# GpSimd makes both parts of every weight chunk, the rounded copy and the rest; ScalarE makes none

## The chip, the cores and the metric

One core of a Trainium2 chip runs the program. A core has a TensorE (matrix products into eight PSUM banks), a VectorE (DVE in the profile), a ScalarE (ACT), a GpSimd (POOL) and a SyncE (SP), which here only issues DMAs. The metric is the device time of one execution in microseconds.

## The reference

Two transformer blocks in a row on one sequence of S = 512 tokens of D = 1024 numbers, all float32.

```python
# first block, x: 512 x 1024, mem: 256 x 1024
h = rmsnorm(x, g_mix);  z = h @ w_in            # q, k, v, gates of all three branches
y_sb = stick_breaking_attention(q, k, v)        # 8 heads of 128
qk   = silu(causal_conv4(ml_q | ml_k))          # 4 taps along the tokens, 2048 columns
y_ml = rmsnorm_by_head(mlstm(qk, v, i, f)) * sigmoid(ml_o)      # 4 heads of 256
kv   = rmsnorm(mem, g_mem) @ w_mem_kv
y_x  = cross_attention(rmsnorm(x_q), rmsnorm(mem_k), mem_v)     # 4 heads of 256
mixed = sum(sigmoid(gate_b) * (y_b @ w_b) for b in (sb, ml, x))
x = x + mixed @ w_out
x = x + square(relu(rmsnorm(x, g_mlp) @ w_ff1)) @ w_ff2         # 4096 wide

# second block, ctx: 256 x 1024, c: a vector that modulates
sh1, sc1, g1, sh2, sc2, g2 = split(silu(c) @ w_mod + b_mod)
proj = ada_norm(x, sh1, sc1) @ w_in
ys = pool_mixer, fourier_mixer, hyena_mixer (two long convolutions by spectra),
     neighbourhood_attention (8 x 64 grid, and the context's keys and values)
x = x + g1 * (sum(sigmoid(gates_b) * (y_b @ w_branch_b)) @ w_out)
u, g = split(ada_norm(x, sh2, sc2) @ ffn_w_up)                  # 2816 wide each
x = x + g2 * ((silu(conv3(g)) * u) @ ffn_w_down)
return rmsnorm(x, final_g)
```

## The kernel before

**The stream.** All the weights come from HBM as one stream of 408 chunks of 128 x 1024 float32 (512 KB each). A chunk is as a rule one column tile of a weight matrix, all 1024 rows of it, so eight blocks of 128 x 128. A plan fixes the order once; each chunk has a name and goes to slot c % 4. A slot has three tiles of 128 x 1024: `raw` (as loaded), `whi` (the chunk rounded to the short format that TensorE multiplies at full rate) and `wlo` (what rounding left out, raw - whi). Activations are kept in the same two parts. TensorE adds three products for each block: whi with the high part, whi with the low part, wlo with the high part.

**Who makes the parts.** SyncE loads chunk c (`load_chunks`, L195) once the rest of chunk c - 4 is made. ScalarE makes `whi` (`split_high`, L209, the activation at L214): it waits for the load and until TensorE has used chunk c - 4. GpSimd makes `wlo` (`split_low`, L217, the tensor_tensor at L220) as soon as `whi` is there; it has no other work. TensorE waits for `wlo` and then uses the chunk.

**Order.** Each engine's program is written out by hand as one queue of instructions, with waits on counting semaphores (`Signal`). ScalarE's calls of `split_high` therefore stand at some 50 places between its other work (copies from PSUM, exponents, sigmoids, squares), and an instruction behind a call waits until the calls before it are through. GpSimd's queue is a single loop over 408 chunks.

**Units of TensorE.** `tile_unit` (L240 to L242) makes one chunk into one bank, 24 matmuls of 512 columns. `group_unit` (L258 to L260) takes the first four chunks behind a norm together, block by block, because the norm's parts come one after another; so it needs its fourth chunk early. `rows_unit` (L276 to L278) makes values with the tokens on the partitions. L1159 to L1161 are the second layers of the two MLPs.

**Stages, in order, with the names that the rows use.**
- The first norm: `mix_sq` (square L291, product L318), `hlo` L333. Queries, keys, values of the first attention, then its eight heads (`sb_sp` L535).
- The gated projections, then the mLSTM's inputs: for 16 chunks VectorE runs a convolution of four taps, `ml_acc` (a tensor_scalar at L689 and three scalar_tensor_tensor at L692), with the product of its SiLU at L700. TensorE then meets the mLSTM's heads (first wait at L707).
- `ml_out`: per head VectorE scales four pieces `ml_hst` (L822), TensorE turns them (L797), VectorE makes `ml_row` L829 and `ml_ylo` L834.
- Cross attention: the memory's norm (`mem_sq` L291), keys and values for 256 tokens (`x_memhi`, `x_memlo`), four heads with the probabilities `x_p` (L1040; TensorE's turn of them at L981).
- `w_out`, the context's keys and values (`ctx_sq`, `vctx` L1111), the MLP.
- The second block's projections; then the grid attention (`na_p` L1799, heads of 64) beside the two rounds of the Hyena filters: products of spectra `hy_yc` (L1682, L1686), `hy_ys` (the same helper), their high parts by ScalarE (`hy_ych` L1659, `hy_ysh` L1664), the low parts `hy_ycl` L1702 and `hy_ysl` L1709, and TensorE's products back at L1540 to L1542.
- The merge with four gates, `w_out_2`, and the last block: 22 pairs of chunks, for each pair a convolution of three taps `gacc` (L2024, L2027), its SiLU's product (L2030), `gu` L2035 and `ffn_lo` L2038 on VectorE. A last norm ends the program.

Of the kernel before, what the change touches and what calls it, by code (L numbers as in the profile page):

```python
# [12 lines left out]
KT = D // P  # L13
# [11 lines left out]
GATES2 = 4  # L25
# [95 lines left out]
def program(nc, t):  # L121
# [309 lines left out]
    def start_act(q):  # L431
        for k in range(KT):
            q.wait_ge(*got[f"x{k // 2}"].at("in"))
            norm_mix.square(q, k)
        norm_mix.root(q)
        split_high(q, LEAD)
        for k in range(KT):
            norm_mix.high(q, k, hhi)
            if k == 0:
                split_high(q)  # L440
        setup_act(q)
        split_high(q, 3)
        for i in range(KT):
            b = slot_bank("sbq", i)
            if i >= 4:
                split_high(q)
            q.wait_ge(*used.at("sbq", i))
            q.wait_ge(*norm_dve.at("mix", "lo", KT - 1))
            q.e.activation(sb_q[:, i, :], bank[b][:], ACT.Copy, scale=SB_HD ** -0.5).then_inc(*sb_act.up("q", i))
            take(sb_act, "sbq", i)  # L450
        for i in range(KT):
            split_high(q)
# [42 lines left out]
    def sb_head_act(q, h):  # L495
        e = q.e
        if h:
            q.wait_ge(*sb_dve.at("masked", h - 1))
        for c in range(TT):
            q.wait_ge(*sb_pe.at("z", h, c))  # L500
            e.activation(tmp[:, span(c)], bank[4 + c][:, 0:S - P * c], ACT.Abs).then_inc(*sb_act.up("abs", h, c))
        q.wait_ge(*sb_act.at("abs", h, TT - 1))
        e.activation(tmp[:], tmp[:], ACT.Exp, scale=-1.0).then_inc(*sb_act.up("exp", h))
        q.wait_ge(*sb_act.at("exp", h))
        e.activation(tmp[:], tmp[:], ACT.Ln, bias=1.0).then_inc(*sb_act.up("ln", h))
        split_high(q)
# [3 lines left out]
        split_high(q)  # L510
# [41 lines left out]
    def gated_act(q, name, gate_raw, bias_at, sigs, beside=None):  # L552
        for u in range(KT):
            if u >= 2:
                q.wait_ge(*gate_dve.at(name, "mult", u - 2))
            q.e.activation(sigs[u % 2][:], gate_raw[:, u, :], ACT.Sigmoid, bias=col("b_gate", bias_at + u)).then_inc(*gate_act.up(name, u))
            split_high(q)
            if beside and u:
                beside(q, u - 1)
# [57 lines left out]
    def ml_in_act(q):  # L617
        e = q.e
        split_high(q, 2)
# [13 lines left out]
        for half in range(2):  # L633
            split_high(q, 4)
# [5 lines left out]
        for i in range(2 * KT):  # L640
            p = i % 2
            split_high(q)
# [86 lines left out]
    def ml_head_act(q, h):  # L729
# [12 lines left out]
        split_high(q)  # L742
# [13 lines left out]
        split_high(q, 3)  # L756
# [44 lines left out]
    def ml_out_act(q):  # L801
        q.wait_ge(*ml_act.at("square", ML_HEADS - 1, TT - 1))
        q.e.activation(ssq, ssq, ACT.Sqrt, bias=epsc, scale=1.0 / ML_HD).then_inc(*ml_act.up("root"))
        for h in range(ML_HEADS):
            if h % 2 == 0:
                split_high(q, 4)
# [77 lines left out]
    def x_in_act(q):  # L884
        e = q.e
        for h in range(X_HEADS):
            for k in range(2):
                b = x_query_bank(h, k)
                split_high(q)
# [10 lines left out]
            split_high(q, 2)  # L900
# [9 lines left out]
        split_high(q)  # L910
        for k in range(KT):
            norm_mem.high(q, k, memhi)
        split_high(q, 3)
        for i in range(KT):
            if i >= 4:
                split_high(q)
# [4 lines left out]
        for half in range(2):  # L921
            for n in range(4):
                split_high(q)
# [71 lines left out]
    def x_head_act(q, h):  # L995
# [8 lines left out]
        split_high(q)  # L1004
# [10 lines left out]
        split_high(q, 2)  # L1015
# [3 lines left out]
        split_high(q)  # L1019
# [61 lines left out]
    def out_act(q):  # L1081
        split_high(q)
        mix_high(q, KT - 1)
        split_high(q, 3)
        for i in range(KT):
            if i >= 4:
                split_high(q)
# [13 lines left out]
        split_high(q)  # L1101
        split_high(q)
        for b in range(2):
# [3 lines left out]
            split_high(q)  # L1107
        split_high(q)
# [84 lines left out]
    def mlp_act(q):  # L1193
        e = q.e
        for half in range(2):
            if half == 0:
                split_high(q, 3)
            for u in range(HALF):
                i, p = HALF * half + u, u % 2
                if half or u >= 4:  # L1200
                    split_high(q)
# [8 lines left out]
            for g in range(2):  # L1210
                split_high(q, HALF // 2)
# [252 lines left out]
    def proj_act(q):  # L1464
        e, filters = q.e, filters_act(q)
        norm_tokens.root(q)
        split_high(q)
# [3 lines left out]
        split_high(q, 3)  # L1471
        for i in range(14):
            if i >= 3:
                next(filters, None)
            if i >= 4:
                split_high(q)
# [12 lines left out]
        split_high(q, 2)  # L1489
# [4 lines left out]
        split_high(q, 4)  # L1494
# [69 lines left out]
    def fnet_act(q):  # L1564
# [4 lines left out]
        split_high(q, 4)  # L1569
# [67 lines left out]
    def hyena_act(q, o):  # L1637
# [9 lines left out]
        for part, dst in (("cos", zc), ("sin", zs)):  # L1647
# [7 lines left out]
            split_high(q, 2)  # L1655
# [6 lines left out]
        split_high(q, 2)  # L1662
# [3 lines left out]
        for n in range(2):  # L1666
            yield
            split_high(q)
            if n == 0:
                yield  # L1670
# [227 lines left out]
    def merge_act(q):  # L1898
# [8 lines left out]
        for u in range(KT):  # L1907
            for b in range(GATES2):
                split_high(q, 2 if b == GATES2 - 1 else 1)
# [6 lines left out]
            if u == KT - 1:  # L1916
                split_high(q)
            q.wait_ge(*mg_dve.at("merged", u))
            e.activation(mghi[:, u, :], mg[:], ACT.Copy).then_inc(*mg_act.up("hi", u))
        split_high(q, 3)  # L1920
        for i in range(KT):
            if i >= 4:
                split_high(q)
# [55 lines left out]
    def ffn_act(q):  # L1979
        e = q.e  # L1980
        norm_ffn.root(q)
        split_high(q)
# [3 lines left out]
        split_high(q, 3)  # L1986
        for i in range(FFN_TILES):
            p = i % 2
            if i >= 2:
                split_high(q)  # L1990
# [9 lines left out]
            if i >= 2:  # L2000
                split_high(q)
            q.wait_ge(*v_dve.at("u", i))
            e.activation(fhi[:, i, :], gu[:], ACT.Copy).then_inc(*v_act.up("hi", i))
        for g in range(2):
            split_high(q, FFN_TILES // 2)
# [68 lines left out]
    def scalar_program(q):  # L2074
# [20 lines left out]
        assert at_chunk["hi"] == TOTAL  # L2095
# [31 lines left out]
    def pool_program(q):  # L2127
        split_low(q)
# [279 lines left out]
```

## Time and profile before

| | |
|---|---|
| time, median of 3 runs | 2425.56 us (2425.03 to 2426.66) |
| the profiled execution | 2425.49 us, span 2423.5 us |
| mean granted clock of TensorE | 0.967 of full speed |
| HBM read | 225.06 MB |

The time is the device's for the whole execution; the span goes from the first to the last instruction in the trace. Busy times of the engines, the costliest groups of instructions and the chain of waits stand in the rows below. Two of the page's lines of tenths (forty slices of the span, 60.6 us each, 9 is 90% or more) show how even the work is:

```
PE   6999999989789899999999988977699998999997
PEclk8999999999889899999999998998999999999999
```

TensorE's clock is below nine tenths in the slices in which TensorE has idled, at the start, in slices 11, 12 and 14 (the mLSTM, then the memory's norm), and in 28 and 31.

### The profile page before, as it was taken

How to read it: one execution, taken by the hardware profiler on the slowest of the kernel's cores; microseconds unless marked ns; L12 is line 12 of the kernel's file. 1: busy time of each engine (PE TensorE's matmuls, PEld its weight loads, DVE VectorE, ACT ScalarE, POOL GpSimd, SP SyncE). 2: the span in 40 equal slices, each digit the busy share in tenths (PEclk: the TensorE clock that was granted, in tenths of full speed). 3: DMA queues.
4: the chain of work that ended last, by engine and by line, in shares of the span. 5: the costliest groups of instructions: out<-in, count | busy, mean ns of one | idle time of the engine just before them, and what ended most of it. 6: DMA issues, size and time to landing. Idle time of an engine off the chain costs nothing.

```text
span 2423.5 us, 24419 instructions
## 1 busy us (share of the span) xinstructions
PE 2256.3 (93%) x10216; PEld 1813.6 (75%) x10216; DVE 815.4 (34%) x1108; ACT 895.1 (37%) x1288; POOL 991.3 (41%) x412
## 2 busy tenths in 40 slices
PE   6999999989789899999999988977699998999997
PEld 4877778777567777778888865865588886788886
DVE  3013322492430343533012036365632233633201
ACT  4236553344434444344224232333332223433321
POOL 3434444443445554344444422431334432444441
PEclk8999999999889899999999998998999999999999
DMA  4322233232324433323223221231223322323331
GB/s 148 101 87 87 93 99 96 88 95 79 96 78 148 124 120 96 130 86 114 96 96 96 96 79 65 74 136 35 68 90 96 96 78 70 105 96 96 105 96 44
DMA packets 61987, 228.75 MB, mean 94 GB/s; under 512 B 6996, under 2 KB 7380, under 8 KB 61366
## 3 DMA queue, kind: packets, MB, share of 16 engines
q1 hardware_dynamic: 61878, 227.19, 29.3%
q8 instruction: 81, 1.33, 0.2%
q14 instruction: 28, 0.23, 0.0%
HBM read 225.06 MB, written 2.10 MB: 94 GB/s over the span
## 4 chain that ended last, share of the span: by engine, by line
PE 85%; DVE 9%; ACT 4%; issue 1%; DMA 0%; POOL 0%; DVEq 0%; ACTq 0%
PE bank L240 15%; PE bank L241 15%; PE bank L242 15%; PE bank L1159 4%; PE bank L1161 4%; PE bank L1160 4%; DVE ml_acc L692 2%; PE bank L258 2%; PE bank L259 2%; PE bank L260 2%; PE bank L276 2%; PE bank L278 2%; PE bank L277 2%; PE bank L299 2%; PE bank L481 1%
## 5 line engine op out<-in xcount | busy, mean ns | idle before, releaser
L220 POOL TENSOR_TENSOR wlo<-raw,whi 128x1024 fp32r<-128x1024 f32 x408 | 991.1, 2437 | 1397.7 <-ACT whi L214 1397.5
L214 ACT ACTIVATE whi<-raw 128x1024 fp32r<-128x1024 f32 x408 | 426.0, 1054 | 513.1 <-PE bank L1161 205.4
L240 PE MATMUL bank<-hhi,whi 128*128 128x512 f32 x1440 | 569.7, 396 | 4.6 <-DVE gu L2035 2.0
L241 PE MATMUL bank<-hlo,whi 128*128 128x512 f32 x1440 | 564.0, 392 | 0.0
L242 PE MATMUL bank<-hhi,wlo 128*128 128x512 f32 x1440 | 563.8, 392 | 0.0
L240 PEld LDWEIGHTS bank<-hhi,whi 128*128 128x128 f32 x1440 | 272.7, 189 | 65.4 <-issue 7.9
L242 PEld LDWEIGHTS bank<-hhi,wlo 128*128 128x128 f32 x1440 | 272.4, 189 | 57.6
L241 PEld LDWEIGHTS bank<-hlo,whi 128*128 128x128 f32 x1440 | 272.6, 189 | 57.4 <-issue 1.5
L1159 PE MATMUL bank<-ff_uhi,whi 128*128 128x512 f32 x256 | 100.0, 391 | 0.0
L1160 PE MATMUL bank<-ff_ulo,whi 128*128 128x512 f32 x256 | 99.6, 389 | 0.0
L1161 PE MATMUL bank<-ff_uhi,wlo 128*128 128x512 f32 x256 | 99.6, 389 | 0.0
L258 PE MATMUL bank<-hhi,whi 128*128 128x512 f32 x128 | 53.4, 418 | 27.3 <-DVE hlo L335 13.1
L1159 PE MATMUL bank<-ffn_hi,whi 128*128 128x512 f32 x176 | 68.9, 391 | 0.0
L1160 PE MATMUL bank<-ffn_lo,whi 128*128 128x512 f32 x176 | 68.5, 389 | 0.0
L1161 PE MATMUL bank<-ffn_hi,wlo 128*128 128x512 f32 x176 | 68.5, 389 | 0.0
L1234 DVE TENSOR_TENSOR resid<-bank,resid 128x512 f32<-128x512 f32 x16 | 11.1, 692 | 162.4 <-PE bank L1161 162.4
L692 DVE SCALAR_TENSOR_TENSOR ml_acc<-ml_pad,cols,ml_acc 128x512 f32<-128x512 f32 x48 | 64.5, 1343 | 1.7
L1954 DVE SCALAR_TENSOR_TENSOR resid<-bank,mod,resid 128x512 f32<-128x512 f32 x16 | 12.0, 751 | 156.0 <-PE bank L1161 115.8
L276 PE MATMUL bank<-whi,hhi 128*128 128x512 f32 (+1 forms) x160 | 59.1, 369 | 3.1 <-ACT ml_i L625 1.5
L278 PE MATMUL bank<-wlo,hhi 128*128 128x512 f32 (+1 forms) x160 | 58.9, 368 | 0.0
L277 PE MATMUL bank<-whi,hlo 128*128 128x512 f32 (+1 forms) x160 | 58.9, 368 | 0.0
L1914 ACT ACTIVATE gate<-bank 128x512 f32<-128x512 f32 x32 | 19.1, 598 | 106.9 <-PE bank L242 106.9
(460 smaller groups left out, 3576.3 us busy)
## 6 DMA issues: line engine op xcount, KB each, us to landing
raw<-in_stream_dram SPq DMA_DIRECT2D x408, 512.0 KB, 3.5
x<-in_xT_dram SPq DMA_DIRECT2D x4, 512.0 KB, 5.2
resid<-in_xT_dram SPq DMA_DIRECT2D x1, 2048.0 KB, 7.7
out_dram<-result SPq DMA_DIRECT2D x4, 512.0 KB, 2.7
na_bias<-in_rpb_dram SPq DMA_DIRECT2D x1, 1792.0 KB, 7.4
x_mem<-in_memT_dram SPq DMA_DIRECT2D x1, 1024.0 KB, 4.9
ctx<-in_ctxT_dram SPq DMA_DIRECT2D x1, 1024.0 KB, 9.8
consts<-in_consts_dram SPq DMA_DIRECT2D x1, 704.0 KB, 10.8
```

Source lines behind the costliest of these rows:

```text
L214: q.e.activation(whi[c % SLOTS][:], raw[c % SLOTS][:], ACT.Copy).then_inc(*hi_made.up(*NAMES[c]))
L220: q.e.tensor_tensor(wlo[c % SLOTS][:], raw[c % SLOTS][:], whi[c % SLOTS][:].bitcast(F32), ALU.subtract).then_inc(*lo_made.up(*NAMES[c]))
L240: e.matmul(out, wh[:, w], hi[:, k, 0:cols], start=(k == 0), stop=False)
L241: e.matmul(out, wh[:, w], lo[:, k, 0:cols], start=False, stop=False)
L242: i = e.matmul(out, wl[:, w], hi[:, k, 0:cols], start=False, stop=(k == KT - 1))
L276: e.matmul(out, hi[:, k, tok], wh[:, w], start=(k == 0), stop=False)
L277: e.matmul(out, lo[:, k, tok], wh[:, w], start=False, stop=False)
L278: i = e.matmul(out, hi[:, k, tok], wl[:, w], start=False, stop=(k == KT - 1))
L692: e.scalar_tensor_tensor(acc[p][:], pad[p][:, tap:tap + S], col("conv_w", i + 16 * tap), acc[p][:], ALU.mult, ALU.add).then_inc(*ml_dve.up ...
L1159: e.matmul(bank[b][:], wh[:, w], hi[:, k, :], start=(k == 0), stop=False)
L1160: e.matmul(bank[b][:], wh[:, w], lo[:, k, :], start=False, stop=False)
L1161: i = e.matmul(bank[b][:], wl[:, w], hi[:, k, :], start=False, stop=(k == nk - 1))
```

## The change

`split_high` and `split_low` become one function, `split`, which is the whole program of GpSimd. For every chunk it waits for the load and for the use of the chunk four before, makes the rounded copy with a tensor_copy, waits for that copy's own signal and makes the rest as before. Every call of `split_high` goes out of ScalarE's program. The signals, the four slots, the loads and TensorE's waits stay as they are.

```diff
-    def split_high(q, n=1):
-        for c in range(at_chunk["hi"], min(at_chunk["hi"] + n, TOTAL)):
+    def split(q):
+
+        for c in range(TOTAL):
             q.wait_ge(*raw_in[c % SLOTS].at(*NAMES[c]))
             if c >= SLOTS:
                 q.wait_ge(*used.at(*NAMES[c - SLOTS]))
-            q.e.activation(whi[c % SLOTS][:], raw[c % SLOTS][:], ACT.Copy).then_inc(*hi_made.up(*NAMES[c]))
-            at_chunk["hi"] += 1
-
-    def split_low(q):
-        for c in range(TOTAL):
+            q.e.tensor_copy(whi[c % SLOTS][:], raw[c % SLOTS][:]).then_inc(*hi_made.up(*NAMES[c]))
             q.wait_ge(*hi_made.at(*NAMES[c]))
             q.e.tensor_tensor(wlo[c % SLOTS][:], raw[c % SLOTS][:], whi[c % SLOTS][:].bitcast(F32), ALU.subtract).then_inc(*lo_made.up(*NAMES[c]))
...
@@ -433,28 +430,20 @@
         norm_mix.root(q)
-        split_high(q, LEAD)
         for k in range(KT):
             norm_mix.high(q, k, hhi)
-            if k == 0:
-                split_high(q)
         setup_act(q)
-        split_high(q, 3)
...
@@ -802,8 +782,6 @@
         for h in range(ML_HEADS):
-            if h % 2 == 0:
-                split_high(q, 4)
             for c in range(2):
                 q.wait_ge(*ml_dve.at("row", h, c))
...
@@ -1652,20 +1600,17 @@
-            split_high(q, 2)
             yield
         yield
         q.wait_ge(*hy_dve.at("yc", o, 1))
         e.activation(ych[:], yc[:], ACT.Copy).then_inc(*hy_act.up("ych", o))
         yield
         yield
-        split_high(q, 2)
         q.wait_ge(*hy_dve.at("ys", o, 1))
         e.activation(ysh[:], ys[:], ACT.Copy).then_inc(*hy_act.up("ysh", o))
...
@@ -2125,7 +2057,7 @@
     def pool_program(q):
-        split_low(q)
+        split(q)
```

The parts left out are the other calls of `split_high` in ScalarE's program, each taken out in the same way.

## Rows read from the trace of the kernel before

**Rows 1.** The page, part 1: engine, busy us, share of the span, instructions.

```profile
PE 2256.3 (93%) x10216; PEld 1813.6 (75%) x10216; DVE 815.4 (34%) x1108; ACT 895.1 (37%) x1288; POOL 991.3 (41%) x412
```

**Rows 2.** Part 5, costliest groups: busy us, mean ns, then idle before.

```profile
L220 POOL TENSOR_TENSOR wlo<-raw,whi 128x1024 fp32r<-128x1024 f32 x408 | 991.1, 2437 | 1397.7 <-ACT whi L214 1397.5
L214 ACT ACTIVATE whi<-raw 128x1024 fp32r<-128x1024 f32 x408 | 426.0, 1054 | 513.1 <-PE bank L1161 205.4
```

**Rows 3.** Part 4, the chain that ended last, by engine.

```profile
PE 85%; DVE 9%; ACT 4%; issue 1%; DMA 0%; POOL 0%; DVEq 0%; ACTq 0%
```

**Rows 4.** Timeline of POOL, early stage: start us, us, operation, idle before it.

```profile
65.10 2.39 POOL L220 TENSOR_TENSOR wlo<-raw,whi 128x1024 fp32r<-128x1024 f32 x1 [3.05 <-ACT whi L214]
```

**Rows 5.** TensorE's waits: its line, whom it waited for, us in total, times, longest.

```profile
PE bank L797 <- DVE ml_hst L822: 22.6, 4, 8.4
...
PE bank L1540 <- DVE hy_ycl L1702: 10.8, 2, 5.4
PE bank L707 <- ACT small L658: 7.9, 1, 7.9
...
PE bank L1540 <- DVE hy_ysl L1709: 5.9, 2, 2.9
...
PE bank L981 <- DVE x_p L1040: 4.6, 4, 1.1
...
PE bank L299 <- ACT mem_sq L291: 3.1, 2, 1.5
...
PE bank L479 <- DVE sb_sp L535: 1.9, 1, 1.9
...
PE bank L258 <- ACT vctx L1111: 1.6, 1, 1.6
...
PE bank L299 <- ACT ctx_sq L291: 1.5, 2, 1.3
```

**Rows 6.** Timeline of VectorE in the convolution stage, two turns.

```profile
507.85 0.55 DVE L689 TENSOR_SCALAR ml_acc<-ml_pad,cols 128x512 f32<-128x512 f32 x1
508.43 4.34 DVE L692 SCALAR_TENSOR_TENSOR ml_acc<-ml_pad,cols,ml_acc 128x512 f32<-128x512 f32 x3
...
519.12 0.55 DVE L689 TENSOR_SCALAR ml_acc<-ml_pad,cols 128x512 f32<-128x512 f32 x1
```

**Rows 7.** Timeline of VectorE, one turn of the last block's convolution.

```profile
2170.64 0.55 DVE L2024 TENSOR_SCALAR gacc<-gpad,cols 128x512 f32<-128x512 f32 x1 [3.99 <-ACT gpad L1994]
2171.22 1.54 DVE L2027 SCALAR_TENSOR_TENSOR gacc<-gpad,cols,gacc 128x512 f32<-128x512 f32 x2
2173.46 0.69 DVE L2030 TENSOR_TENSOR gacc<-gacc,gsg 128x512 f32<-128x512 f32 x1 [0.70 <-ACT gsg L1999]
```

**Rows 8.** Timeline of POOL, the memory's keys and values.

```profile
822.21 18.89 POOL L220 TENSOR_TENSOR wlo<-raw,whi 128x1024 fp32r<-128x1024 f32 x8 [13.53 <-ACT whi L214]
```

**Rows 9.** Timeline of PE there: first matmul of the first and last chunk.

```profile
824.63 0.39 PE L240 MATMUL bank<-x_memhi,whi 128*128 128x256 f32 x1 [1.50 <-POOL wlo L220]
...
858.92 0.58 PE L276 MATMUL bank<-whi,x_memhi 128*128 128x512 f32 x1
```

**Rows 10.** Timeline of VectorE, turned rows: first and second head.

```profile
642.55 7.92 DVE L822 TENSOR_SCALAR ml_hst<-ml_hm,small 128x256 f32<-128x256 f32 x4
...
659.23 1.13 DVE L822 TENSOR_SCALAR ml_hst<-ml_hm,small 128x256 f32<-128x256 f32 x4
```

**Rows 11.** Chain of waits, 1620 to 1660 us: start us, us, what.

```profile
1626.08 1.88 ACT whi L214 x2
...
1629.79 2.84 DVE hy_yc L1682
...
1649.37 1.89 ACT whi L214 x2
```

**Rows 12.** Timeline of VectorE, cross attention's first head.

```profile
891.06 3.30 DVE L1040 TENSOR_SCALAR x_p<-x_p,small 128x256 f32<-128x256 f32 x4
```

**Rows 13.** Chain of waits at the start of the program.

```profile
18.93 5.48 DVE mix_sq L318 x2
```

More of the change, by code:

```diff
@@ L451, in start_act @@
         for i in range(KT):
-            split_high(q)
             q.wait_ge(*used.at("sbk", i))
@@ L505, in sb_head_act @@
         e.activation(tmp[:], tmp[:], ACT.Ln, bias=1.0).then_inc(*sb_act.up("ln", h))
-        split_high(q)
         q.wait_ge(*used.at("gate0", h))
@@ L509, in sb_head_act @@
         take(sb_act, "gate0", h)
-        split_high(q)
         q.wait_ge(*used.at("mo", h))
@@ L633, in ml_in_act @@
         for half in range(2):
-            split_high(q, 4)
             q.wait_ge(*used.at("mv", half, 3))
@@ L641, in ml_in_act @@
             p = i % 2
-            split_high(q)
             q.wait_ge(*used.at(*CONV[i]))
@@ L741, in ml_head_act @@
                 take(ml_act, "ml max", h)
-        split_high(q)
         q.wait_ge(*used.at("gate1", 2 * h))
@@ L804, in ml_out_act @@
         for h in range(ML_HEADS):
-            if h % 2 == 0:
-                split_high(q, 4)
             for c in range(2):
@@ L888, in x_in_act @@
                 b = x_query_bank(h, k)
-                split_high(q)
                 if h == 0:
@@ L899, in x_in_act @@
                 take(x_act, "xq", 2 * h + k)
-            split_high(q, 2)
             if 1 <= h < 3:
@@ L922, in x_in_act @@
             for n in range(4):
-                split_high(q)
                 if n % 2 == 0:
@@ L1003, in x_head_act @@
             take(x_act, "x logits", h, tt)
-        split_high(q)
         q.wait_ge(*used.at("memv", 1, 3))
@@ L1014, in x_head_act @@
             take(x_act, "x turned", h, mt)
-        split_high(q, 2)
         for c in range(2):
@@ L1100, in out_act @@
         norm_mlp.root(q)
-        split_high(q)
-        split_high(q)
         for b in range(2):
@@ L1106, in out_act @@
             take(ctx_act, "ctxk", b)
-            split_high(q)
-        split_high(q)
         q.wait_ge(*used.at("ctxv", 1))
@@ L1195, in mlp_act @@
         for half in range(2):
-            if half == 0:
-                split_high(q, 3)
             for u in range(HALF):
                 i, p = HALF * half + u, u % 2
-                if half or u >= 4:
-                    split_high(q)
                 q.wait_ge(*u_dve.at("relu", i))
@@ L1210, in mlp_act @@
             for g in range(2):
-                split_high(q, HALF // 2)
                 if half:
@@ L1466, in proj_act @@
         norm_tokens.root(q)
-        split_high(q)
         for k in range(KT):
@@ L1470, in proj_act @@
             norm_tokens.high(q, k, hhi, mod[:, SH1 + k, 0:1])
-        split_high(q, 3)
         for i in range(14):
@@ L1474, in proj_act @@
                 next(filters, None)
-            if i >= 4:
-                split_high(q)
             b = slot_bank("proj", i)
@@ L1488, in proj_act @@
             take(pj_act, "proj", i)
-        split_high(q, 2)
         q.wait_ge(*used.at("nv", 1))
@@ L1493, in proj_act @@
             take(pj_act, "nv", "rows", tt)
-        split_high(q, 4)
     def proj_dve(q):
@@ L1568, in fnet_act @@
             q.e.activation(fvh[:, tt, :], bank[4 + tt][:], ACT.Copy).then_inc(*fn_act.up("hi", tt))
-        split_high(q, 4)
         for i in range(2):
@@ L1654, in hyena_act @@
                 take(hy_act, "z spectrum", o, part, n)
-            split_high(q, 2)
             yield
@@ L1661, in hyena_act @@
         yield
-        split_high(q, 2)
         q.wait_ge(*hy_dve.at("ys", o, 1))
@@ L1667, in hyena_act @@
             yield
-            split_high(q)
             if n == 0:
@@ L1908, in merge_act @@
             for b in range(GATES2):
-                split_high(q, 2 if b == GATES2 - 1 else 1)
                 q.wait_ge(*used.at("gates", u, b))
@@ L1981, in ffn_act @@
         norm_ffn.root(q)
-        split_high(q)
         for k in range(KT):
@@ L1985, in ffn_act @@
             norm_ffn.high(q, k, hhi, mod[:, SH2 + k, 0:1])
-        split_high(q, 3)
         for i in range(FFN_TILES):
@@ L1989, in ffn_act @@
             if i >= 2:
-                split_high(q)
                 q.wait_ge(*v_dve.at("conv", i - 2, 2))
@@ L2004, in ffn_act @@
         for g in range(2):
-            split_high(q, FFN_TILES // 2)
             for o in range(4):
@@ L2094, in scalar_program @@
         ffn_act(q)
-        assert at_chunk["hi"] == TOTAL
     def vector_program(q):
```

20 lines of the change are left out of this document (removed).

## The prediction

> **What bounds the kernel now.** I read the page's busy line first [rows 1]: TensorE is busy 93% of a 2423.5 us span, so whatever other engines gain or lose can only show in the 7% that is left, or by making it larger. The page's costliest groups [rows 2] give the two operations that the change concerns: ScalarE makes 408 rounded copies of 1054 ns (426 us in all), GpSimd makes 408 rests of 2437 ns (991 us). The chain of waits [rows 3] lies 85% on TensorE, 9% on VectorE, 4% on ScalarE and 0% on GpSimd. So neither operation sets the pace on average, and the reader has to go to the stages. In an undisturbed one [rows 4] GpSimd idles 3.05 us before a rest of 2.39 us, so it starts one every 5.44 us, the time that TensorE needs for one chunk. That idle time is the cover for the copy. It is missing in three kinds of places, and these carry the sum. TensorE's waits in order of size [rows 5] show where its 7% goes: above all to VectorE results in short stages (ml_hst, hy_ycl, hy_ysl, x_p), some with ScalarE in front of them.
>
> **What the change does.** 408 ScalarE copies go, 408 GpSimd copies come, on a queue that holds nothing but the split. Three queues are touched. ScalarE loses the copies and also their waits for a used chunk, behind which its own work stood. GpSimd now takes a chunk as soon as TensorE has used the chunk four before it; each rest stands behind its own copy, and nothing else stands behind either. SyncE's loads still wait for the rest of four chunks earlier, and in the undisturbed stages that comes no later than before.
>
> **Price of a copy on GpSimd.** No row shows one. From below: ScalarE's 1054 ns for the same operation and shape. From above: GpSimd's own 2437 ns for the same shape with two inputs [rows 2]. I take half of the latter, one input of two, 1.22 us, near the lower end and on the engine that will do it; both ends stay for the range. GpSimd then needs 1.22 + 0.07 (a step as now from copy to rest) + 2.39 = 3.7 us per chunk, against 5.44 us.
>
> The Trainium skill (GPSIMD Engine Reference, section 3.1) puts a one-input body at 1.03 cycles an element where the port alone limits it, and at 1.8 in its best unrolled loop. At 1.2 GHz that gives an estimate of 0.9 or 1.5 us for 1024 elements; the sum below would end some 7 us lower or 8 us higher. No run here shows it.
>
> **Loss 1: the convolution stage.** A rest on GpSimd holds up VectorE's instructions with several inputs from SBUF. In [rows 6] three taps take 4.34 us, with a rest beside them; in the last block two such taps take 1.54 us without one [rows 7], so three would take 2.31, and each rest costs VectorE 2.03 us. The loop starts at 507.85 and again two turns later at 519.12, so a turn takes 5.64 us, more than TensorE's 5.44. VectorE bounds this stage and TensorE waits 7.9 us at its end (L707, [rows 5]). If a copy holds VectorE in the same proportion, it costs 1.22 x 2.03 / 2.437 = 1.0 us. Each of 16 turns meets one copy: 16 us. Bounds: 14 us at 1.054 us a copy, 32 us at 2.437; 0 if a copy doesn't hold VectorE at all.
>
> The Trainium skill (SBUF — State Buffer, section "Who interferes with whom") says that a VectorE instruction with two SBUF inputs contends with any GpSimd instruction that reads SBUF, and that the later one waits for the whole of the earlier. By that the copy costs VectorE as I took it, and a copy that costs nothing is excluded. The trace shows the rule for the rests (2.03 us), not for a copy.
>
> **Loss 2: the memory keys and values.** These 12 chunks are half work for TensorE. GpSimd makes eight rests without a pause in 18.89 us, 2.36 each [rows 8], and TensorE's first of these chunks starts at 824.63, the last at 858.92 [rows 9]: 3.1 us a chunk. At 3.7 us GpSimd becomes the bound: the first is ready at 821.1 + 3.7 = 824.8 (its rest began at 822.21, a ScalarE copy after the slot came free), the twelfth 11 x 3.7 later, at 865.5: 6.6 us late. Bounds: 4 us at 1.054, 21 us at 2.437.
>
> **Loss 3: the turned rows (ml_out).** VectorE's four ml_hst instructions take 7.92 us when GpSimd works beside them, 1.13 us when it idles [rows 10]. They alternate today, since ScalarE comes late with its copies. Afterwards GpSimd starts when TensorE has used the two short chunks, which is when the next four instructions start. Two of the four rounds that were quick get up to 7.4 us (two chunks), so 14 us come; 6 us (two rounds, each a copy of 1.06 and a wait of 2 us in ScalarE's queue) and 3.5 us of waits before ml_ylo go. I take +4, from -3 to +8.
>
> **Loss 4.** The fourth chunk of a group and the restart behind it have little slack; a copy that is 0.17 us longer than ScalarE's costs together some 1 us, at 2.437 up to 5.
>
> **No loss in the last block.** There VectorE needs, for two chunks (10.88 us), 0.55 + 1.54 + 0.69 and another of the last form, 3.5 us, of such instructions [rows 7]; GpSimd's two copies and rests hold it 2 x 3.0 = 6.0 us. Together 9.5 us, covered by 1.4. At 2.437 us a copy it would be 11.6, and 22 turns x 0.7 = 15 us would come.
>
> **Gains: ScalarE's copies that stood in front of something.** In the position filters beside the grid attention [rows 11] two copies (1.88 us) stand before the exponent, and the rests that follow hold hy_yc for 2.84 instead of 0.7 us; two more (1.89) stand before hy_ysh. GpSimd will have done these four chunks before. Twice over two rounds: 2 x (1.88 + 1.89 + 2.14) = 11.8 us, within the 10.8 + 5.9 us that TensorE waits there for hy_ycl and hy_ysl [rows 5]. Others by the same reading of [rows 5]: in the cross attention x_p is held 3.30 us [rows 12], instead of about 1.1 for four such free ones in [rows 10], by a rest that ScalarE started late; three of its four waits go, 3.4 us (the first head still has loss 2's backlog). mem_sq 3.1 us. ctx_sq and vctx, one copy of 1.06 us and one wait of 1.3: 2.4 us. At the start VectorE's first two products take 5.48 us [rows 13] beside rests that will have begun as soon as a chunk lands: 2 us. The first masked row (L479's wait): 1 us. Sum 23.7 us; between 8 us (VectorE's next wait takes the place in all but the last four) and 30 us.
>
> **Sum.** 16.2 + 6.6 + 4 + 1 = 27.8 us lost, 23.7 us gained: +4 us. The profiled execution took 2425.49 us (2.0 us more than its span), 0.07 under the median of 2425.56, so 2429 us, within or just past what can be told from no change: I count a difference from 0.2%, 4.85 us.
>
> **Rivals.**
> (a) Slower: GpSimd's copy costs nearer a two-input pass, and GpSimd becomes the bound wherever chunks are short. For it: its one known price. Against: it has one input. It decides from about 1.5 us a copy. At 1.8 us: convolutions 24, memory 13, ml_out 6, others 2, gains 22: +23, 2449 us; at 2.437, where the last block joins, 2480.
> (b) Faster: a copy doesn't hold VectorE, or holds it only while it would idle. For it: two taps of each three run unhindered. Against: the convolution loop has no idle time, so any hold shows. Then loss 1 goes and loss 3 shrinks to nothing: 8 lost, 24 gained, 2409 us.
> (c) Slower: the losses come, the gains don't. VectorE's products then meet copies and rests in other places, above all hy_ys, whose six products run today with GpSimd idle. With 8 us gained: 2445 us. Against: GpSimd is idle longer in front of these.
>
> **Chances.** Forecast 0.44 (2420 to 2440: faster 0.06, same 0.23, slower 0.15), (a) 0.23, (b) 0.24, (c) 0.09. So faster 0.30, same 0.23, slower 0.47. The range from 2406 to 2470 leaves out the far part of (a) and a little of (b).
>
> **What the profile would show.** The copy's mean on GpSimd: 1.05 to 1.35 us for the forecast, 1.5 or more for (a). The distance of two turns of the convolution loop: 13.3 us for the forecast (11.3 for (b), over 14 for (a)), and TensorE's wait at L707 or for banks inside the stage larger by the difference. Rests and copies without a pause over the twelve memory chunks, and TensorE waiting for wlo there 6 to 7 us in all. No ScalarE before na_p and hy_ysh, hy_ycl's wait down from 5.4 us to some 3. x_p down to about 1.1 us in heads two to four. The forecast is wrong if the copy is outside its bounds, if VectorE takes turns of 5.6 us although copies run beside it, or if TensorE's waits of 10.8 and 5.9 us stay.

## The result and the profile after

The changed kernel takes 2437.58 us (median of 5 runs, 2436.49 to 2439.03) against 2426.66 us (5 runs, 2425.03 to 2428.20): ratio 1.0046, 95% interval [1.0035, 1.0057]. It is 11 us slower, where 4 us were forecast (2429 us) with a range of 2406 to 2470; the sign had a chance of 0.47.

From the page of the profiled execution (2437.58 us, span 2435.8): the engines, the chain that ended last by engine, and the two operations of the split in the order busy us, mean ns, idle before.

```profile
PE 2259.2 (93%) x10216; PEld 1816.2 (75%) x10216; DVE 959.3 (39%) x1108; ACT 497.0 (20%) x880; POOL 1440.0 (59%) x820
...
PE 82%; DVE 12%; ACT 3%; POOL 2%; issue 1%; DMA 0%; DVEq 0%; POOLq 0%; ACTq 0%
...
L217 POOL TENSOR_TENSOR wlo<-raw,whi 128x1024 fp32r<-128x1024 f32 x408 | 995.5, 2440 | 32.6
L215 POOL CAST whi<-raw 128x1024 fp32r<-128x1024 f32 x408 | 450.0, 1103 | 928.7 <-PE bank L239 494.2
```

The copy costs 1103 ns on GpSimd (median of the 408: 1042), nearly what it cost on ScalarE [rows 2]. ScalarE's busy time falls by 398 us, GpSimd's grows by 449. The row to look at is VectorE's: 1108 instructions as before, but 959 us busy instead of 815 [rows 1]. It does the same work and is busy 144 us longer; it is being held. GpSimd itself stays at 59%.

TensorE's waits in the same columns as [rows 5]:

```profile
PE bank L689 <- ACT small L640: 20.3, 1, 20.3
PE bank L777 <- DVE ml_hst L800: 18.1, 4, 6.6
PE bank L1696 <- DVE na_p L1804: 13.5, 4, 4.3
...
PE bank L1229 <- issue: 11.6, 1, 11.6
...
PE bank L1489 <- DVE hy_ysl L1654: 8.8, 2, 4.9
PE bank L1396 <- DVE filt L1292: 7.1, 2, 4.1
PE bank L1489 <- DVE hy_ycl L1647: 6.4, 2, 3.2
PE bank L296 <- ACT mlp_sq L288: 5.7, 1, 5.7
...
PE bank L952 <- DVE x_p L1008: 3.3, 1, 3.3
...
PE bank L237 <- POOL wlo L217: 2.5, 4, 1.5
```

Against [rows 5], the wait at the end of the convolutions (L707 there, L689 here) grew from 7.9 to 20.3 us; ml_hst, hy_ycl and x_p fell; hy_ysl rose from 5.9 to 8.8; and waits have grown that the prediction did not touch: filt from 4.1 to 7.1 us, mlp_sq from 1.2 to 5.7, and one put down to "issue" from 7.3 to 11.6.

**The ledger.** TensorE runs the same 10216 matmuls in both kernels, so the start of one and the same matmul in both traces gives the lag at that point, and its steps say which stage gained or lost. This is the reading that settled most of what follows (us; plus is behind):

| stage, up to the matmul that started at (before, after) | lag | step | forecast for it |
|---|---|---|---|
| first norm (52.27, 48.95) | -3.3 | -3.3 | -2 |
| first masked row (177.42, 171.91) | -5.5 | -2.2 | -1 |
| convolutions (546.94, 553.79) | +6.9 | +12.4 | +16 |
| turned rows (684.38, 687.82) | +3.4 | -3.4 | +4 |
| memory's norm (809.01, 806.58) | -2.4 | -5.9 | -3 |
| memory's keys, values, first head (874.73, 881.47) | +6.7 | +9.2 | +7 |
| other heads, context's norm (1018.12, 1019.78) | +1.7 | -5.1 | -6 |
| w_out and the context (1054.03, 1062.13) | +8.1 | +6.4 | 0 |
| MLP (1432.62, 1441.35) | +8.7 | +0.6 | +1 |
| filters, pooling (1499.63, 1516.94) | +17.3 | +8.6 | 0 |
| into the grid attention (1606.45, 1625.41) | +19.0 | +1.7 | 0 |
| Hyena rounds (1761.94, 1777.69) | +15.8 | -3.2 | -12 |
| merge, last norm (2073.86, 2083.70) | +9.8 | -5.9 | 0 |
| first tiles of the last block (2093.64, 2105.87) | +12.2 | +2.4 | 0 |
| to the last matmul | +12.4 | +0.1 | 0 |

Losses 41.4 us, gains 29.0. The forecast had 27.8 and 23.7.

**Where it is lost: the hold, seen in two rows.** VectorE in the convolution stage (start us, us, operation):

```profile
507.60 2.43 DVE L671 TENSOR_SCALAR ml_acc<-ml_pad,cols 128x512 f32<-128x512 f32 x1
510.06 2.98 DVE L674 SCALAR_TENSOR_TENSOR ml_acc<-ml_pad,cols,ml_acc 128x512 f32<-128x512 f32 x3
512.97 2.88 DVE L682 TENSOR_TENSOR ml_qk<-ml_acc,ml_csig 128x512 f32<-128x512 f32 x1
515.96 0.55 DVE L671 TENSOR_SCALAR ml_acc<-ml_pad,cols 128x512 f32<-128x512 f32 x1
```

and GpSimd at the same time:

```profile
507.03 2.71 POOL L217 TENSOR_TENSOR wlo<-raw,whi 128x1024 fp32r<-128x1024 f32 x1
511.03 1.47 POOL L215 CAST whi<-raw 128x1024 fp32r<-128x1024 f32 x1 [1.29 <-PE bank L239]
512.58 2.72 POOL L217 TENSOR_TENSOR wlo<-raw,whi 128x1024 fp32r<-128x1024 f32 x1
```

The tensor_scalar that takes 0.55 us alone takes 2.43 because a rest began 0.57 us before it; it ends 0.29 us after the rest. The three taps take 2.98 instead of 2.3 because a copy began beside them, and the product at 512.97 ends 0.55 us after the second rest. The copy at 511.03 was itself held (1.47 instead of 1.04): the two engines take turns, instruction for instruction. A turn of the loop took 8.36 us here and 7.3 us on the mean of the nine from 464 to 529 us, against 5.64 before [rows 6].

The same in the stage that the forecast missed, w_out with the context's products (VectorE):

```profile
1045.17 1.66 DVE L315 SCALAR_TENSOR_TENSOR ctx_sq<-ctx,small,ctx_r 128x256 f32<-128x256 f32 x2
1046.75 3.01 DVE L332 SCALAR_TENSOR_TENSOR ctxlo<-ctx_sq,mod,ctxhi 128x256 fp32r<-128x256 f32 x2
...
1051.82 3.74 DVE L315 SCALAR_TENSOR_TENSOR ctx_sq<-ctx,small,ctx_r 128x256 f32<-128x256 f32 x2
```

Such a pair takes 0.9 us where GpSimd is idle, as in the trace before:

```profile
1045.91 0.88 DVE L318 SCALAR_TENSOR_TENSOR ctx_sq<-ctx,small,ctx_r 128x256 f32<-128x256 f32 x2
```

From 1020 to 1060 us VectorE is busy 32.2 of 40 us here and 23.7 before; its next tile's work starts every 6.7 us, and TensorE, which needs 5.44, waits 5.7 us for mlp_sq. After that wait the granted clock falls to its lower level (mean of that stretch 0.95 instead of 1.00; the next products start every 0.21 us instead of 0.12), which is another 1.7 us of the 6.4.

At the filters the wait put down to "issue" ends with a chain of small VectorE instructions that makes the angles of a sine. The three of them with two inputs took, before and after,

```profile
1456.98 2.12 DVE L1258 SCALAR_TENSOR_TENSOR fa<-fb,fa 64x512 f32<-64x512 f32 x3
...
1465.58 6.89 DVE L1213 SCALAR_TENSOR_TENSOR fa<-fb,fa 64x512 f32<-64x512 f32 x3
```

Before, GpSimd's three rests there were over at 1456.2 us; in the changed kernel four copies and four rests run from 1457.2 to 1471.9 us, across the chain.

GpSimd as the bound, at the memory's keys and values:

```profile
820.08 1.04 POOL L215 CAST whi<-raw 128x1024 fp32r<-128x1024 f32 x1 [11.34 <-PE bank L257]
821.20 2.36 POOL L217 TENSOR_TENSOR wlo<-raw,whi 128x1024 fp32r<-128x1024 f32 x1
823.50 1.04 POOL L215 CAST whi<-raw 128x1024 fp32r<-128x1024 f32 x1
...
858.54 1.24 POOL L215 CAST whi<-raw 128x1024 fp32r<-128x1024 f32 x1
```

Eleven chunks lie between the first copy and the last row, (858.54 - 820.08) / 11 = 3.50 us each, without a pause (forecast 3.7; TensorE took 3.1 before).

### The profile page after: what moved, and what is told of

Its sections match the earlier page's. It is cut to its first block, busy times and chain, and to the rows that moved or that the text cites. A ratio compares the mean times of both kernels' runs of the same rounds, so it can differ in the third digit from the quotient of the medians.

```text
span 2435.8 us, 24580 instructions
## 1 busy us (share of the span) xinstructions
PE 2259.2 (93%) x10216; PEld 1816.2 (75%) x10216; DVE 959.3 (39%) x1108; ACT 497.0 (20%) x880; POOL 1440.0 (59%) x820
## 4 chain that ended last, share of the span: by engine, by line
PE 82%; DVE 12%; ACT 3%; POOL 2%; issue 1%; DMA 0%; DVEq 0%; POOLq 0%; ACTq 0%
PE bank L237 14%; PE bank L239 14%; PE bank L238 14%; PE bank L1121 4%; PE bank L1119 4%; PE bank L1120 4%; DVE ml_acc L674 2%; PE bank L255 2%; PE bank L256 2%; PE bank L257 2%; PE bank L273 1%; PE bank L275 1%; PE bank L274 1%; PE bank L470 1%; POOL wlo L217 1%; PE bank L296 1%
## 5 line engine op out<-in xcount | busy, mean ns | idle before, releaser
L215 POOL CAST whi<-raw 128x1024 fp32r<-128x1024 f32 x408 | 450.0, 1103 | 928.7 <-PE bank L239 494.2
L1184 DVE TENSOR_TENSOR ff_ulo<-ff_t,ff_uhi 128x512 fp32r<-128x512 f32 x32 | 65.8, 2057 | 43.7 <-ACT ff_uhi L1165 43.7
L1960 DVE SCALAR_TENSOR_TENSOR gacc<-gpad,cols,gacc 128x512 f32<-128x512 f32 x44 | 70.6, 1605 | 1.6
L1161 ACT ACTIVATE ff_t<-ff_r 128x512 f32<-128x512 f32 x32 | 20.2, 632 | 222.6 <-DVE ff_r L1181 222.6
```

The lines of the kernel that those rows point to most:

```text
L215: q.e.tensor_copy(whi[c % SLOTS][:], raw[c % SLOTS][:]).then_inc(*hi_made.up(*NAMES[c]))
L1960: e.scalar_tensor_tensor(gacc[p][:], gpad[p][:, tap:tap + S], col("ffn_conv_w", i + tap * FFN_TILES), gacc[p][:], ALU.mult, ALU.add).then_ ...
```

## The experiments

All times are compared with the kernel before, run on the same chip beside them; a difference in us with a ratio is the ratio less one, times the time before. Theory: a GpSimd copy holds VectorE as a rest does, which costs time wherever VectorE bounds a stage; ScalarE's freed queue gives time back elsewhere. Rivals: GpSimd's own pace is what counts; or GpSimd, no longer paced by ScalarE, does the harm by running ahead.

**Losses alone.** One more copy on GpSimd, nothing taken from ScalarE.

```diff
             q.wait_ge(*hi_made.at(*NAMES[c]))
+            q.e.tensor_copy(wlo[c % SLOTS][:], raw[c % SLOTS][:]).then_inc(*spare.up(*NAMES[c]))
+            q.wait_ge(*spare.at(*NAMES[c]))
             q.e.tensor_tensor(wlo[c % SLOTS][:], raw[c % SLOTS][:], ...)
```

> The kernel before, with one more GpSimd copy (raw to wlo, which the rest then overwrites) ahead of each of the 408 rests; ScalarE keeps its copies and its order. Theory (a GpSimd copy holds VectorE, and that costs time wherever VectorE bounds a stage): the places in which the changed kernel fell behind lose alone what they lost there, 12.4 us in the convolutions, 9.2 from the memory's keys to the first cross attention head, 6.4 at w_out and the context, 8.6 at the filters and the pooling, 4.4 at two others, together 41 us; 2455 to 2475 us. Rival 1 (only GpSimd's own pace counts, where chunks are short): some 9 us, 2431 to 2438. Rival 2 (the loss comes from GpSimd running ahead once ScalarE no longer paces it): under 5 us, 2425 to 2431.

Measured 2464.8 us, ratio 1.0159 [1.0144, 1.0174], so 38.6 us. The total is the theory's, but the stages are not all those that it named. The ledger of this run (profiled execution, against the kernel before) has +9.6 us in the convolutions, +10.7 at the memory's keys and values, +4.2 in the MLP and +6.2 at the filters, but -0.3 at w_out, where TensorE's wait for mlp_sq stays at 1.2 us, and +11.4 in the Hyena rounds, where the changed kernel lost nothing. That the sum fits is in part luck. In three stages running ahead isn't needed for the loss, since ScalarE still paces every chunk here; at w_out it took copies without that pace (the second kernel of **Stages alone**), and why a paced copy is free there wasn't separated.

**Gains alone.** GpSimd runs one instruction per chunk.

```diff
-            q.e.tensor_copy(whi[c % SLOTS][:], raw[c % SLOTS][:]).then_inc(*hi_made.up(*NAMES[c]))
-            q.wait_ge(*hi_made.at(*NAMES[c]))
-            q.e.tensor_tensor(wlo[c % SLOTS][:], raw[c % SLOTS][:], whi[c % SLOTS][:].bitcast(F32), ALU.subtract)...
+            q.e.tensor_tensor(whi[c % SLOTS][:], raw[c % SLOTS][:], raw[c % SLOTS][:], ALU.mult)...
-        return whi[c % SLOTS], wlo[c % SLOTS]
+        return whi[c % SLOTS], whi[c % SLOTS]
```

> The changed kernel without the copy: GpSimd makes one product raw times raw per chunk (two inputs, one instruction of the rest's size) into whi, and TensorE takes that tile for both parts. The weights' values and the third product are thus others; order, loads and waits are the changed kernel's. Theory: this leaves only what ScalarE's freed queue gives, the stages in which the changed kernel came ahead (start 3.3, masked row 2.2, turned rows 3.4, memory norm 3.7, cross attention 3.8, context 1.4, Hyena 4, last block's start 5: 27 us), and more in the Hyena filters, where VectorE's products meet no copies; 2392 to 2402 us. Rival (the gains need GpSimd's own copy, or are given back by VectorE's next wait): 2412 or more.

Measured 2372.25 us, ratio 0.9781 [0.9767, 0.9796]: 20 us below the range that I gave. The group of GpSimd (busy us, mean ns, idle before) shows why the kernel wasn't the one that I meant:

```profile
L215 POOL TENSOR_TENSOR whi<-raw 128x1024 fp32r<-128x1024 f32 x408 | 778.8, 1915 | 1554.6 <-PE bank L237 911.8 <-PE bank L1119 184.2 <-PE bank L255 138.7
```

The product of one tile with itself takes 1.92 us, the rest 2.44; whether the one tile or the other operation makes the difference wasn't separated. So the instruction also got shorter, and with it every hold. Repeated with a second tile, of zeros, as the other operand (raw minus zeros into whi):

> The kernel that left the copy out, with GpSimd's one instruction per chunk reading two different tiles (raw minus a tile of zeros) instead of raw twice; TensorE takes the result for both parts, so the third product is the first again. In the first such kernel the instruction took 1.92 us, where the rest takes 2.44. Theory (the 25 us beyond what was expected there came from the shorter hold of VectorE and of chunks that come one after another): the instruction takes about 2.44 us again, and the time is 2395 to 2405. Rival (they came from the missing step from copy to rest, whatever its length): 2372 to 2382.

```profile
L219 POOL TENSOR_TENSOR whi<-raw,wlo 128x1024 fp32r<-128x1024 f32 x408 | 987.8, 2428 | 1364.7 <-PE bank L241 786.5 <-PE bank L1123 159.2 <-PE bank L259 138.7
```

Measured 2393.75 us, ratio 0.9862 [0.9847, 0.9877], 1 us outside my range: the instruction's length was the cause. 0.51 us less on GpSimd, 408 times, was worth 21.5 us. Taking ScalarE's copies out gives 33 us where no copy comes in on GpSimd; a chunk is also ready one step earlier there, and what share that has is open. Losses and gains alone come to some +5, not +11, and by stage they add less well than that: at w_out -0.3 and -0.1 us stand against +6.4 in the changed kernel, in the Hyena rounds +11.4 and -3.7 against -3.2. At the filters the kernel without a copy lost 3.3 us too (its waits there are 8.2 and 5.8 us, against 7.3 and 4.1), so a part of the 8.6 there comes from rests that stand elsewhere once ScalarE doesn't pace them.

**Stages alone.** The copies of some chunks on GpSimd, all others on ScalarE.

```diff
+    def by_act(c):
+        return not 76 <= c <= 93
...
+            if not by_act(c):
+                continue
...
+            else:
+                q.wait_ge(*raw_in[c % SLOTS].at(*NAMES[c]))
+                if c >= SLOTS:
+                    q.wait_ge(*used.at(*NAMES[c - SLOTS]))
+                q.e.tensor_copy(whi[c % SLOTS][:], raw[c % SLOTS][:]).then_inc(*hi_pool.up(*NAMES[c]))
+                q.wait_ge(*hi_pool.at(*NAMES[c]))
```

> The kernel before with GpSimd making the copies of 18 chunks alone, those that it splits while the four-tap convolutions run (numbers 76 to 93); ScalarE makes the other 390. Theory: the convolution stage ends some 12 us later, TensorE's wait before the mLSTM heads goes from 7.9 to about 20 us, and nothing else moves; 2434 to 2441 us. Rival 1 (GpSimd's pace): the stage has over 11 us of slack per chunk, so no change, 2424 to 2428. Rival 2 (the convolution's loss in the changed kernel is made elsewhere, by chunks made ahead of it): under 4 us.

Measured 2439.97 us, ratio 1.0057 [1.0040, 1.0074], 13.8 us from 18 copies. TensorE's wait:

```profile
PE bank L721 <- ACT small L672: 20.3, 1, 20.3
```

It is the changed kernel's to the tenth. The other two stages are the same edit with other numbers.

> The kernel before with GpSimd making the copies of 28 chunks alone, those at w_out and the context (182 to 193) and at the position filters and the pooling (258 to 273): the two stages that the prediction did not price. Theory (VectorE bounds them, or comes to bound them, and the copies hold it): TensorE's wait for mlp_sq goes from 1.2 to about 5.7 us, those for the filters from 7.3 and 4.1 to about 11.6 and 7, the clock falls for a while after each, 2426 to some 2441 us (2437 to 2444). Rival (the loss there belongs to chunks that GpSimd makes ahead of these stages): 2426 to 2431.

Measured 2440.80 us, ratio 1.0058 [1.0043, 1.0073], 14.1 us from 28 copies; TensorE's waits:

```profile
PE bank L1288 <- issue: 11.6, 1, 11.6
PE bank L1455 <- DVE filt L1351: 7.1, 2, 4.1
PE bank L313 <- ACT mlp_sq L305: 5.8, 1, 5.8
```

These are the changed kernel's waits again, so the two stages that the forecast had left out cost as much as the one on which it spent most words.

> The kernel before with GpSimd making the copies of 20 chunks alone (138 to 157: the memory's keys and values and those that the first cross attention head takes). Theory (GpSimd's pace bounds these half-size chunks, at 1.04 + 2.4 us and its step each): what the changed kernel lost here between 809 and 881 us, 9.2 us, comes alone, two thirds of it before the twelfth chunk's end and the rest at the first head (VectorE's x_p held by the backlog, and the clock after it): 2426 to some 2435 us (2432 to 2438). Rival (there was a loss only because the changed kernel came into this stage earlier than its loads): 2424 to 2429.

Measured 2433.40 us, ratio 1.0025 [1.0015, 1.0034], 6 us (4 to 8): the pace of GpSimd is a loss of its own here, at the low end of what I expected. These three kernels, 13.8 + 14.1 + 6 = 34 us, stand against the 36.6 us of the same stages in the ledger (12.4 + 9.2 + 6.4 + 8.6).

**Same work, moved.** The changed kernel, with GpSimd waiting before chunk 90, which TensorE takes 8 us after the last product of the convolutions, 41 us after GpSimd has made it.

```diff
         for c in range(TOTAL):
+            if NAMES[c] == ("gate1", 0):
+                q.wait_ge(*ml_dve.at("silu", 2 * KT - 1))
             q.wait_ge(*raw_in[c % SLOTS].at(*NAMES[c]))
```

> The changed kernel, with GpSimd waiting for the last product of the convolutions before it splits chunk 90, the first that TensorE needs after the mLSTM's first head; the four copies and rests of chunks 90 to 93, 13.8 us of GpSimd, are so moved out of the convolution stage and behind it. The work is the same. Theory (what costs time is that a GpSimd instruction holds VectorE while VectorE bounds the stage): TensorE's wait before the mLSTM heads falls from 20.3 to about 8 us, 2437 to some 2425 us (2421 to 2429). Rival (GpSimd's work has to be done anyway, and later chunks come late instead): 2435 or more, with waits for wlo after the stage.

Measured 2425.46 us, ratio 0.9992 [0.9983, 1.0001]; the wait before the mLSTM heads is

```profile
PE bank L691 <- ACT small L642: 9.4, 1, 9.4
```

One wait on GpSimd's queue takes back the whole 11 us of the change. Not an instruction of work was saved; four chunks were kept out of VectorE's way, their rests as well as their copies. With ScalarE making these copies (the mixed kernel below) the same wait gave 2.8 us, against 10.8 in the convolutions' step of the ledger here, so the larger part goes with the copies. This excludes GpSimd's pace as the cause in this stage.

**What in a GpSimd instruction holds.** A memset ahead of the rest in the kernel before, for the 18 chunks.

```diff
+            if 76 <= c <= 93:
+                q.e.memset(wlo[c % SLOTS][:].bitcast(F32), 0.0).then_inc(*spare.up(*NAMES[c]))
+                q.wait_ge(*spare.at(*NAMES[c]))
```

> The kernel before, with GpSimd writing zeros over the tile of the rest (128 x 1024, a memset) ahead of the rests of chunks 76 to 93: a GpSimd instruction that reads nothing. It tells whether a pass that only writes holds VectorE as a copy does. If it does: as with the extra copies, which put the end of the convolution stage 9 us later, times its duration over 1.04 us; 2433 to 2437 us. If only reading holds VectorE: 2424 to 2428 us.

Measured 2429.79 us, ratio 1.0013 [1.0003, 1.0023], between the two answers. The traces decide: VectorE,

```profile
512.05 2.33 DVE L697 SCALAR_TENSOR_TENSOR ml_acc<-ml_pad,cols,ml_acc 128x512 f32<-128x512 f32 x3
514.30 2.89 DVE L705 TENSOR_TENSOR ml_qk<-ml_acc,ml_csig 128x512 f32<-128x512 f32 x1
```

and GpSimd:

```profile
512.96 0.96 POOL L223 MEMSET wlo<- 128x1024 f32 x1 [4.32 <-ACT whi L214]
513.99 2.65 POOL L225 TENSOR_TENSOR wlo<-raw,whi 128x1024 fp32r<-128x1024 f32 x1
```

Three taps run at their free 2.33 us with a memset right across them; the rest behind it holds the next product. So it is GpSimd's reading that holds a VectorE instruction with two inputs. The tensor_scalar, which reads one tile, is held as well: by a rest (2.43 us above), and once by a memset (0.97 us instead of 0.55). The 3 us that were lost lie in this stage too: its fifteen turns took 86.9 us instead of 84.4, and TensorE's wait behind them was 10.3 us instead of 7.9. That one tensor_scalar, and rests that come 1 us later in VectorE's loop, are what the traces show for it; how they divide wasn't separated.

**A mixed kernel, and where to put GpSimd's work.** ScalarE keeps 78 copies, GpSimd makes 330 (the text of the expectation miscounts them as 310).

```diff
+    def by_act(c):
+        return 74 <= c <= 97 or 138 <= c <= 157 or 182 <= c <= 193 or 258 <= c <= 273 or 346 <= c <= 351
```

> ScalarE keeps the copies in the five stages in which the changed kernel fell behind (chunks 74 to 97 convolutions, 138 to 157 memory, 182 to 193 w_out and context, 258 to 273 filters, 346 to 351 the last block's first tiles), GpSimd makes the other 310. Theory (losses and gains sit in different stages and add up): the gains of 23 to 27 us without the losses, 2398 to 2406 us. Rival (what one stage gains is only what the next takes back, or the switch between the two engines costs): 2415 us or more.

Measured 2401.21 us, ratio 0.9892 [0.9877, 0.9907]: faster than both kernels, and as the ledger says (29.0 us of gains, 25 us measured). Its largest remaining waits of the kind were for hy_ysl, 11.0 us. VectorE there:

```profile
1619.97 2.85 DVE L1696 TENSOR_TENSOR hy_ys<-hy_zc,hy_ks 128x512 f32<-128x512 f32 x1
1622.86 1.41 DVE L1698 TENSOR_TENSOR hy_t<-hy_zs,hy_kr 128x512 f32<-128x512 f32 x1
1624.30 2.72 DVE L1700 TENSOR_TENSOR hy_ys<-hy_ys,hy_t 128x512 f32<-128x512 f32 x1
1626.94 0.68 DVE L1696 TENSOR_TENSOR hy_ys<-hy_zc,hy_ks 128x512 f32<-128x512 f32 x1
```

A rest, a copy and a rest hold three products by 4.9 us, and the chunks that GpSimd makes there are used 40 us later. So I let it wait for the products, in the changed kernel:

```diff
+            if NAMES[c] == ("hy", 1, "cos", 0):
+                q.wait_ge(*hy_dve.at("ys", 0, 1))
+            if NAMES[c] == ("gates", 0, 0):
+                q.wait_ge(*hy_dve.at("ys", 1, 1))
```

> The changed kernel, with GpSimd waiting for VectorE's last hy_ys product of a Hyena round before it splits the two chunks that come free in front of it (286 and 287, 294 and 295; TensorE takes them over 30 us later). Theory: the three products that met copies and rests there run in 0.7 us each, TensorE's wait for hy_ysl falls from 8.8 us in all to about 2.5, 2437 to some 2431 us (2428 to 2434). Rival (the chain through the grid attention takes the time back, as VectorE's next wait): 2436 or more.

Measured 2438.46 us, ratio 1.0044 [1.0029, 1.0059], no gain: the rival. The waits for hy_ysl did fall, and those for na_p rose (13.5 in the changed kernel):

```profile
PE bank L1700 <- DVE na_p L1808: 19.3, 6, 4.3
...
PE bank L1493 <- DVE hy_ysl L1658: 3.2, 2, 1.6
```

The copies and rests now met the softmax that comes next on VectorE (one na_p took 2.69 us instead of 0.62). The same waits with the one before chunk 90, on the mixed kernel:

> The mixed kernel (ScalarE copies in the five stages that had fallen behind, GpSimd elsewhere) with both waits of GpSimd, the one before chunk 90 and those in the Hyena rounds. Theory: the convolution stage loses three rests' hold of 2.03 us (6 us of TensorE's wait of 7.9), the Hyena rounds 8 us of the 11 us that TensorE waits for hy_ysl; 2401 to some 2387 us (2383 to 2392). Rival: the waits delay later chunks and give nothing, 2398 to 2406.

Measured 2396.39 us, ratio 0.9869 [0.9854, 0.9884], a third of the 14 us that I expected. The rounds lost to na_p again (18.8 us); and the convolution stage gave 2.8 us (its wait went from 7.9 to 5.1), not 6, since VectorE caught up with TensorE's tiles before the stage's end and the rest of that wait is ScalarE's and VectorE's own chain behind the last tile.

Last, with GpSimd's pairs put behind those heads of the grid attention after which VectorE idles:

```diff
+            behind = {("hy", 1, "cos", 0): (0, 1, 3), ("hy", 1, "sin", 0): (1, 0, 0), ("gates", 0, 0): (1, 1, 2), ("gates", 0, 2): (1, 1, 3)}
+            if NAMES[c] in behind:
+                q.wait_ge(*na_dve.at("p", *behind[NAMES[c]]))
```

> The mixed kernel with the wait before chunk 90, and in the Hyena rounds GpSimd's pairs of chunks not behind hy_ys but each behind the next grid attention head after which VectorE idles for 4 to 6 us (286 and 288 behind the eighth and ninth head, 294 and 296 behind the fifteenth and sixteenth). Theory: in the kernel with the waits behind hy_ys the hold had moved to na_p (TensorE's wait for it went from 13.5 to 18.8 us); put where VectorE idles it costs nothing, and na_p's wait is 12 to 14 us with hy_ysl's at 2.6: 2396 to some 2390 us (2386 to 2393). Rival (these chunks meet VectorE's next work wherever they stand): 2394 or more.

```profile
PE bank L1770 <- DVE na_p L1878: 11.2, 4, 3.5
...
PE bank L1559 <- DVE hy_ysl L1728: 1.6, 2, 0.9
```

Measured 2382.89 us, ratio 0.9816 [0.9800, 0.9833]: 44 us under the kernel before, 3 us better than my range. It has the same instructions as the mixed kernel; five waits on GpSimd's queue are worth 18 us. Against the run before it the waits for na_p and hy_ysl fell by 8.6 us together, and the rounds became 13.8 us shorter: with less waiting the granted clock also rose, from a mean of 0.90 in these rounds to 0.94.

## Why the prediction came out as it did

- **The copy's price** (1.22 us taken, 1.054 to 2.437 as bounds): 1.10. Rival (a) fell with it. From the figures of the Trainium skill (GPSIMD Engine Reference, section 3.1) the estimate was 0.9 or 1.5; the runs show 1.04 undisturbed, nearer the first.
- **Loss 1** (16 us): 12.4 in the ledger, 13.8 alone. Right in mechanism; the step "each of 16 turns meets one copy" was off. GpSimd keeps TensorE's 5.44 us while VectorE's turn stretches to 7.3, so a turn meets 1.3 chunks (two turns took 14.5 us, not 13.3, which was the sign set for rival (a)); GpSimd then runs out at chunk 93, and the last turns take 3.62 us, free. The price of the hold was off too: where each turn meets just one copy (the losses alone) a turn takes 6.3 us, 0.7 more than before, not 1.0. That these errors nearly cancel is luck.
- The Trainium skill (SBUF — State Buffer, section "Who interferes with whom") says that a VectorE instruction with two inputs from SBUF contends with GpSimd instructions that read SBUF, not with those that only write. The trace agrees on both sides: 2.98 us for three taps beside a copy, 2.33 beside a memset. Rival (b) fell with the first.
- **Loss 2** (6.6 us): the rate was right (3.50 us a chunk), 6 us alone. In the ledger 9.2, of which 5.6 lie in the twelve chunks; the backlog also reached the first attention head (TensorE's wait for x_p there 3.3 instead of 1.1 us).
- **Loss 3** (+4 us): wrong in sign, -3.4. The step "two of the four rounds that were quick get up to 7.4 us" failed: GpSimd spreads its chunks over all four rounds, and the two quick ones came to 4.07 us each. The four rounds took 21.3 us instead of 15.5, so 5.8 us came and not 14, while some 9 us of waits went, as forecast (9.5). The rows that answer to [rows 10], first to third round:

```profile
649.16 6.19 DVE L800 TENSOR_SCALAR ml_hst<-ml_hm,small 128x256 f32<-128x256 f32 x4
...
659.54 4.07 DVE L800 TENSOR_SCALAR ml_hst<-ml_hm,small 128x256 f32<-128x256 f32 x4
...
668.10 6.93 DVE L800 TENSOR_SCALAR ml_hst<-ml_hm,small 128x256 f32<-128x256 f32 x4
```

- **The last block** (no loss): right, from 2094 us on the lag stays at 12.2 to 12.4.
- **The step that failed: the list of places without cover.** "It is missing in three kinds of places" was read off the stages in which TensorE already waited. It left out w_out with the context and the filters with the pooling, 15 us in the ledger and 14.1 alone. At w_out TensorE did not wait much before (mlp_sq 1.2 us); VectorE had some 16 us of 40 left there, and the copies and the rests, no longer spaced by ScalarE, took it. At the filters it did wait, 7.3 and 4.1 us, and the list has neither wait. The clock showed them as well: the last two slices in which it stood below nine tenths are 25 and 28, not 28 and 31, and slice 25 (1454 to 1515 us) is this stage. The sum that the prediction makes for the last block (VectorE's own time plus GpSimd's, against TensorE's) it does not make for these.
- **The gains** (23.7 us; 29.0 with the turned rows): the heads came as priced (5.1 us of 5.8), the start with the first masked row and the memory's norm at nearly twice their price (5.5 of 3, 5.9 of 3.1). In the Hyena rounds 3.2 us of 11.8 are left, as rival (c) had it: the longest wait for hy_ycl fell from 5.4 to 3.2 us as forecast, but GpSimd's next two chunks fell on the six hy_ys products, and that wait grew. The 5.9 us of the merge and the last norm were not priced at all, and their cause is open.

So the mechanism of the two largest losses was right, but that the sum landed within its range, and with it the sign, is luck: errors of both signs cancelled, with 15 us of losses left out the largest.

## What to carry to other kernels

An instruction moved to an idle engine is not free if that engine shares something with the one that bounds a stage: here what is to be counted is how long the other engine is held, stage by stage, also in stages that have no wait yet. Align the two traces by the bounding engine's instructions and read the steps of the lag; sums over the kernel hid 41 us lost and 29 gained. And before taking such work away, see when its result is needed: chunks that had been made some 40 us before their use cost little once a wait put them where VectorE idles, and a wait that only moved them to VectorE's next work gave nothing.

## What the runs showed that I had not expected

- On GpSimd the product of one 128 x 1024 tile with itself takes 1.92 us, the difference of two such tiles 2.43 (which of the two, tiles or operation, does it is open); the shorter one made the whole kernel 21.5 us faster.
- A GpSimd memset (0.96 us) ran beside VectorE's two-input instructions without holding them; a copy of nearly the same length (1.04 us) did.
- The hold goes both ways. In the convolutions, where VectorE's instructions stood 0.03 us apart, the two engines took turns; beside eleven products of 0.41 us that VectorE ran without a gap (from 1547.8 us of the changed kernel's trace), a copy of 1.04 us took 4.29.
